# A gate table built in groups of eight tokens, each token as two split products on TensorE

**Trace summary.** The page is one execution under the profiler, slowest core; times in us unless marked ns, Lnnn a source line. Parts: engine busy times, 40 slices in busy tenths (PEclk is TensorE's granted clock), DMA queues, the critical chain, the costliest instruction groups (busy, mean ns, idle before and its releaser), DMA issues.

```text
span 1982.6 us, 28835 instructions
## 1 busy us (share of the span) xinstructions
PE 1953.1 (99%) x10195; PEld 1663.2 (84%) x10195; DVE 1643.4 (83%) x3148; ACT 976.4 (49%) x2043; POOL 800.4 (40%) x588
## 2 busy tenths in 40 slices
PE   8999999999999999999999999899999999999999
PEld 8977998987888888888888888688888888888887
DVE  3866345879999999999977776889999999899997
ACT  4266243323787787787877772232222222222221
POOL 0334110001333333433355555645555555555562
PEclk9999999999999999999999999999999999999999
DMA  6110312225789889989899999999999999999995
GB/s 265 43 35 1 138 53 106 72 94 192 260 309 317 315 300 319 316 298 301 306 363 378 377 383 406 368 365 396 397 406 404 406 400 406 406 401 400 400 398 225
DMA packets 203222, 581.27 MB, mean 293 GB/s; under 512 B 19920, under 2 KB 57168, under 8 KB 200912
## 3 DMA queue, kind: packets, MB, share of 16 engines
q0 software_dynamic: 73728, 268.47, 36.5%
q1 hardware_dynamic: 60048, 180.12, 24.3%
q10 hardware_dynamic: 69312, 130.97, 17.5%
HBM read 505.03 MB, written 74.45 MB: 292 GB/s over the span
## 4 chain that ended last, share of the span: by engine, by line
PE 66%; DVE 6%; DMA 2%; ACT 1%; issue 1%; ACTq 0%; SPq 0%; DVEq 0%
PE ps L334 20%; PE ps L335 20%; PE ps L336 20%; PE ps L1508 5%; DMA g_dram<-arena_a 1%; DMA arena_a<-in_uT 1%; DVE w_lo L1083 1%; DVE ring_b L1173 1%; DVE w_raw L1137 1%; DVE ring_c L1173 1%; DVE ring_a L1173 0%; DVE arena_b L1065 0%; DVE ua_lo L1083 0%; DVE arena_b L1062 0%; DVE y_final L1272 0%
## 5 line engine op out<-in xcount | busy, mean ns | idle before, releaser
L334 PE MATMUL ps<-v_hi_slots,w_lo 128*128 128x512 f32 x1024 | 399.7, 390 | 5.8 <-DVE w_lo L1211 5.8
L336 PE MATMUL ps<-v_hi_slots,w_lo 128*128 128x512 f32 x1024 | 399.3, 390 | 0.0
L334 PE MATMUL ps<-feat_hi,w_hi 128*128 128x512 f32 (+1 forms) x936 | 360.8, 385 | 5.7 <-DVE w_lo L1083 3.7
L335 PE MATMUL ps<-feat_lo,w_hi 128*128 128x512 f32 (+1 forms) x936 | 351.8, 376 | 0.0
L336 PE MATMUL ps<-feat_hi,w_lo 128*128 128x512 f32 (+1 forms) x936 | 351.4, 375 | 0.0
L711 ACT ACTIVATE w_lo<-arena_a 128x512 fp32r<-128x512 f32 x128 | 80.9, 632 | 495.4 <-PE ps L336 476.6
L821 POOL DMA_INDIRECT ring_a<-in_u_rows,expert_ids x86 | 115.9, 1348 | 337.0 <-DVE ring_a L1173 175.1
L334 PEld LDWEIGHTS ps<-v_hi_slots,w_lo 128*128 128x128 f32 x1024 | 192.9, 188 | 46.3 <-issue 6.2
L336 PEld LDWEIGHTS ps<-v_hi_slots,w_lo 128*128 128x128 f32 x1024 | 192.9, 188 | 40.1
L334 PEld LDWEIGHTS ps<-feat_hi,w_hi 128*128 128x128 f32 x936 | 177.0, 189 | 35.2 <-DVE w_lo L1083 4.6
L336 PEld LDWEIGHTS ps<-feat_hi,w_lo 128*128 128x128 f32 x936 | 176.5, 189 | 32.0
(11 more groups left out here) (223 smaller groups left out, 4468.8 us busy)
## 6 DMA issues: line engine op xcount, KB each, us to landing
arena_a<-in_v ACTq DMA_DIRECT2D x121, 512.0 KB, 7.4
w_raw<-in_uT SPq DMA_DIRECT2D x85, 512.0 KB, 6.2
g_dram<-arena_a ACTq DMA_DIRECT2D x64, 512.0 KB, 8.7
gel_dram<-arena_b ACTq DMA_DIRECT2D x120, 256.0 KB, 5.5
w_raw<-gel_dram SPq DMA_DIRECT2D x120, 256.0 KB, 7.5
arena_a<-in_uT SPq DMA_DIRECT2D x43, 512.0 KB, 6.5
w_raw<-in_w_all SPq DMA_DIRECT2D x16, 1024.0 KB, 5.5
arena_b<-g_dram SPq DMA_DIRECT2D x32, 512.0 KB, 10.3
```

What stands on the lines that cost most here:

```text
L334: nc.tensor.matmul(out, lh, rh, start=first, stop=False)
L335: nc.tensor.matmul(out, lh, rl, start=False, stop=False)
L336: return nc.tensor.matmul(out, ll, rh, start=False, stop=last)
```

**Timings so far.**

| | us |
|---|---|
| median of 3 | 1984.39 |
| the profiled execution's own time | 1984.46 |
| its span in the profile | 1982.6 |
| PE busy | 1953.1 (99%) |
| DVE busy | 1643.4 (83%) |
| ACT busy | 976.4 (49%) |

**Task.**

```
s = einsum('chpe,hpke->chpk', q, sk); sv, si = top_k(s, 16)
comb = sv[:, :, 0, :, None] + sv[:, :, 1, None, :]; cv, ci = top_k(comb, 16)
e = i1 * 128 + i2                    # i1, i2: the chosen keys
g = softmax(cv)
hid = einsum('cd,chkd->chk', xc, u[e])
a = gelu(hid) * g
out = einsum('chk,chkd->cd', a, v[e])
```

**Modification.** A group is eight tokens and there are 64 groups in the place of 128, over the same slabs. VectorE makes two plain one-hots for a group (by i1 and by i2) in two instructions of 128 x 1024. ScalarE waits for the one by i1 and scales it twice, by the gates' low part into another buffer and by their high part in place, in eight instructions each; it made the gated one-hot from iota alone before, in four and four for four tokens. TensorE makes two matmuls of float32r a token, high and low, in the place of one of float32. One-hots have two buffers in the place of four, h's accumulators three banks in the place of four, and the store of gates and some steps at the end of the loop are moved accordingly.

```diff
-SG = 4
+SG = 8
-        oh_2 = view(Wr_, 0, 4, SG, P)
-        oh_g = view(A_, 15360, 4, SG, P)
+        oh_2, oh_hi, oh_lo = (view(b, 0, 2, SG, P) for b in (oh2_, ohh_, Wl_))
+        gate_parts = [view(b, 0, 2, P) for b in parts_]
...
             def gated_one_hots(g):
-                t = g // 32
+                t = g // 16
                 act.wait_ge(par_ev, t + 1)
-                if g >= 4:
-                    act.wait_ge(g_mm, g - 3)
-                c = (g % 32) * SG
+                act.wait_ge(oh1_ok, g + 1)
+                c = (g % 16) * SG
                 for n in range(SG):
-                    nc.scalar.activation(oh_g[:, g % 4, n, :], iota[:, :], ACT.Abs, scale=-1.0,
-                                         bias=par[:, t % 2, 0, c + n:c + n + 1]).then_inc(oh1_ok, 1)
-                act.wait_ge(oh1_ok, SG * g + SG)
+                    nc.scalar.activation(oh_lo[:, g % 2, n, :], oh_hi[:, g % 2, n, :].bitcast(F32), ACT.Copy,
+                                         scale=gate_parts[t % 2][:, 1, c + n:c + n + 1].bitcast(F32)).then_inc(ohl_ok, 1)
+                act.wait_ge(ohl_ok, SG * g + SG)
                 for n in range(SG):
-                    ins = nc.scalar.activation(oh_g[:, g % 4, n, :], oh_g[:, g % 4, n, :], ACT.Relu, scale=-4.0,
-                                               bias=par[:, t % 2, 2, c + n:c + n + 1])
+                    ins = nc.scalar.activation(oh_hi[:, g % 2, n, :], oh_hi[:, g % 2, n, :].bitcast(F32), ACT.Copy,
+                                               scale=gate_parts[t % 2][:, 0, c + n:c + n + 1].bitcast(F32))
                 ins.then_inc(ohg_ok, 1)
...
-                nc.scalar.activation(gel[:, e % 3, :] if e < NK - CH else gel_kept[e - NK + CH], ps[:, e % 4, :],
+                nc.scalar.activation(gel[:, e % 3, :] if e < NK - CH else gel_kept[e - NK + CH], ps[:, e % 3, :],
...
             def one_hots(g):
-                t = g // 32
+                t = g // 16
                 dve.wait_ge(par_ev, t + 1)
-                if g >= 4:
-                    dve.wait_ge(g_mm, g - 3)
-                c = (g % 32) * SG
-                tt(oh_2[:, g % 4, :, :], iota[:, :].unsqueeze(1).to_broadcast([P, SG, P]),
-                   par[:, t % 2, 1, c:c + SG].unsqueeze(2).to_broadcast([P, SG, P]), ALU.is_equal
-                   ).then_inc(oh2_ok, 1)
+                if g >= 2:
+                    dve.wait_ge(g_mm, g - 1)
+                c = (g % 16) * SG
+                for hot, row, ok in ((oh_hi, 0, oh1_ok), (oh_2, 1, oh2_ok)):
+                    tt(hot[:, g % 2, :, :], iota[:, :].unsqueeze(1).to_broadcast([P, SG, P]),
+                       par[:, t % 2, row, c:c + SG].unsqueeze(2).to_broadcast([P, SG, P]), ALU.is_equal
+                       ).then_inc(ok, 1)
...
                 for n in range(SG):
-                    last = mm(ps[:, 4 + g % 2, n * P:(n + 1) * P], oh_2[:, g % 4, n, :], oh_g[:, g % 4, n, :],
-                              start=True, stop=True)
+                    out = ps[:, 3 + 2 * (g % 2) + n // 4, n % 4 * P:(n % 4 + 1) * P]
+                    mm(out, oh_2[:, g % 2, n, :], oh_hi[:, g % 2, n, :], start=True, stop=False)
+                    last = mm(out, oh_2[:, g % 2, n, :], oh_lo[:, g % 2, n, :], start=False, stop=True)
                 last.then_inc(g_mm, 1)
```

More of the change, by code:

```diff
@@ L141, in build @@
         vh_ = at("v_hi_slots", 24576 + 4096, 4096, F32R)
+        oh2_, ohh_ = at("one_hot_2", 12288, 2048, F32R), at("one_hot_hi", 24576 + 15360, 2048, F32R)
+        parts_ = [at("gate_parts_a", 24576 + 17408, 256, F32R), at("gate_parts_b", 48000 + 3584, 256, F32R)]
         vla_, vlb_ = at("v_lo_slots_a", 24576 + 8192, 2048, F32R), at("v_lo_slots_b", 24576 + 15360, 2048, F32R)
@@ L223, in build @@
         eq = view(B_, 3648, 4, TOPK, TOPK)
-        G_ps = [ps[:, b, :].rearrange("p (t i) -> p i t", i=P) for b in (4, 5)]
+        ps_flat = ps[:, :, :].rearrange("p b x -> p (b x)")
+        G_ps = [ps_flat[:, 512 * b:512 * b + SG * P].rearrange("p (t i) -> p i t", i=P) for b in (3, 5)]
         si_u = [view(b, 0, 4, 2, TOPK) for b in (iu, iu2)]
@@ L269, in build @@
         s_load = [sem(f"s_load{i}") for i in range(2)]
-        s_read, oh2_ok, oh1_ok, ohg_ok, g_mm, g_ev = (
-            sem(n) for n in ("s_read", "oh2_ok", "oh1_ok", "ohg_ok", "g_mm", "g_ev"))
+        s_read, oh2_ok, oh1_ok, ohl_ok, ohg_ok, g_mm, g_ev = (
+            sem(n) for n in ("s_read", "oh2_ok", "oh1_ok", "ohl_ok", "ohg_ok", "g_mm", "g_ev"))
         g_out = [sem(f"g_out{i}") for i in range(2)]
@@ L421, in load_gates @@
                              ).then_inc(G_in[c % 2], 16)
-            v_first = group_slab(8 * NBLK - 9) + 6
+            v_first = group_slab(4 * NBLK - 5) + 6
             for e in range(NK):
@@ L484, in w_split_hi @@
                 nc.scalar.activation(Wh[:, n % 2, :, :], Wr[:, n % 2, :, :], ACT.Copy).then_inc(w_hi, 1)
+            act.dma_start(vecs[:, :], io["vecs"]).then_inc(vec_in, 16)
             act.dma_start(xst[:, 0, :], io["xT"][:, 0, :]).then_inc(xt_in[0], 16)
-            act.dma_start(vecs[:, :], io["vecs"]).then_inc(vec_in, 16)
             act.wait_ge(w_half, 16)
@@ L677, in gated_one_hots @@
             def gated_one_hots(g):
-                t = g // 32
+                t = g // 16
                 act.wait_ge(par_ev, t + 1)
-                if g >= 4:
-                    act.wait_ge(g_mm, g - 3)
-                c = (g % 32) * SG
+                act.wait_ge(oh1_ok, g + 1)
+                c = (g % 16) * SG
                 for n in range(SG):
-                    nc.scalar.activation(oh_g[:, g % 4, n, :], iota[:, :], ACT.Abs, scale=-1.0,
-                                         bias=par[:, t % 2, 0, c + n:c + n + 1]).then_inc(oh1_ok, 1)
-                act.wait_ge(oh1_ok, SG * g + SG)
+                    nc.scalar.activation(oh_lo[:, g % 2, n, :], oh_hi[:, g % 2, n, :].bitcast(F32), ACT.Copy,
+                                         scale=gate_parts[t % 2][:, 1, c + n:c + n + 1].bitcast(F32)).then_inc(ohl_ok, 1)
+                act.wait_ge(ohl_ok, SG * g + SG)
                 for n in range(SG):
-                    ins = nc.scalar.activation(oh_g[:, g % 4, n, :], oh_g[:, g % 4, n, :], ACT.Relu, scale=-4.0,
-                                               bias=par[:, t % 2, 2, c + n:c + n + 1])
+                    ins = nc.scalar.activation(oh_hi[:, g % 2, n, :], oh_hi[:, g % 2, n, :].bitcast(F32), ACT.Copy,
+                                               scale=gate_parts[t % 2][:, 0, c + n:c + n + 1].bitcast(F32))
                 ins.then_inc(ohg_ok, 1)
             def gates_out(g):
-                b = g // 8
+                b = g // 4
                 act.wait_ge(g_mm, g + 1)
-                if g % 8 == 0 and b >= 2:
+                if g % 4 == 0 and b >= 2:
                     act.wait_ge(g_out[b % 2], 64 * (b // 2))
-                nc.scalar.activation(Gst[:, b % 2, :, (g % 8) * SG:(g % 8 + 1) * SG], G_ps[g % 2],
+                nc.scalar.activation(Gst[:, b % 2, :, (g % 4) * SG:(g % 4 + 1) * SG], G_ps[g % 2],
                                      ACT.Copy).then_inc(g_ev, 1)
@@ L714, in store_g @@
                 c0 = 4 * piece
-                act.wait_ge(g_ev, 8 * b + 8)
+                act.wait_ge(g_ev, 4 * b + 4)
                 act.dma_start(g_dram[c0:c0 + 4, :, b, :].rearrange("c p x -> p c x"),
@@ L720, in _ @@
             for e in range(NK):
-                if e == 126:
+                if e == 125:
                     a_split_hi(0)
@@ L738, in _ @@
                 for b in range(NBLK):
-                    if 0 <= e - group_slab(8 * b + 7) - 1 < 4:
-                        store_g(b, e - group_slab(8 * b + 7) - 1)
+                    if 0 <= e - group_slab(4 * b + 3) - 1 < 4:
+                        store_g(b, e - group_slab(4 * b + 3) - 1)
                 for g in groups_in(e):
@@ L745, in _ @@
                 for t in softmax_tiles:
-                    if max(softmax_step[t], 1) == e:
+                    if max(softmax_step[t], 2) == e:
                         exp_of(t)
@@ L1097, in topk_now @@
                         decode(p, keys_of(t, p, h // 4))
-                        if h == 7 and t == p == 0:
-                            u_split_lo(4)
+                        if h == 7 and t == 0:
+                            u_split_lo(4 + p)
                     if t >= DT:
@@ L1143, in take_params @@
                 if t >= 2:
-                    dve.wait_ge(ohg_ok, 32 * (t - 1))
+                    dve.wait_ge(ohg_ok, 16 * (t - 1))
+                steps.step(nc.vector.tensor_copy(gate_parts[t % 2][:, 0, :], ps[:, 7, 256:384]))
+                steps.did(tt(gate_parts[t % 2][:, 1, :], ps[:, 7, 256:384], gate_parts[t % 2][:, 0, :].bitcast(F32),
+                             ALU.subtract))
                 nc.vector.tensor_copy(par[:, t % 2, :, :],
-                                      ps[:, 6, 0:384].rearrange("p (a b) -> p a b", a=3)).then_inc(par_ev, 1)
```

(20 more changed lines are left out.)

**Forecast.** The prediction took the two-slab loop through ScalarE, VectorE and TensorE as the bound where the table is made: 7.1 us a slab, 105 x 0.55 or some 55 us more, little given back, hence 2036 us, range 1985 to 2075.

**After the run.** Slower: a run takes 7.5% more time than it did.

The changed kernel takes 2133.48 us (median of 4, 2127.97 to 2135.83) against 1983.67 us (median of 4, 1981.95 to 1987.4) of the kernel before in the same comparison: a ratio of 1.0749, 95% interval 1.0734 to 1.0763. It is 150 us slower. The profiled execution spans 2129.5 us.

What follows compares the result with a forecast made beforehand.

Steps and rivals of the forecast that it cites:

- The direction: Whole kernel: slower, 2036 us; chance 0.81 of slower by over 0.2%, 0.14 of faster by over 0.2%.
- the loop: Where the table is made: gelu, high part, low part, one-hot, sixteen scalings, then TensorE; 14.1 us for two slabs, against 13.1.
- TensorE's part: End of the two-slab loop: after the scalings TensorE still has the table and twelve matmuls of slab e+2, about 3.7 us.
- the last one: Spreading the loop over 105 slabs: slabs without a group relax it, 7.1 us a slab, some 55 us more.
- The price of the matmuls: TensorE's 1024 table matmuls, now single float32r: 0.06 to 0.11 us each, taking 0 to 50 us off TensorE.
- VectorE's load: VectorE's 128 compares go from 0.685 to about 1.2 us: 66 us more, about 7.0 us a slab while top-k runs.

**Why the prediction was wrong.**

**The main cause of the measured 150 us** is the new hand-over from VectorE to ScalarE in the middle of the loop: ScalarE's sixteen scalings of a group wait for a compare, which waits for VectorE's low part, which waits for ScalarE's own high part; TensorE then stands still ahead of the table and runs behind these holes at a lower clock. With that one dependency taken away and all the work kept (its table holds no gates), the kernel took 2028.4 us in place of 2133.5: 105 us, which hold the waits and the lower clock together. Another 36 us are VectorE's doubled compares, which show only when the hand-over is gone (1992.5 us with both away). 8 us are left unexplained.

**The direction and the loop were right.** I forecast slower by 52 us, by a chain from the end of one slab over gelu, high part, low part, compare and sixteen scalings to the table two slabs later, 14.1 us for two slabs. The trace has that chain, link by link, and where nothing disturbs it, it takes 13.8 to 13.9 us for two slabs (11 of 40 times). It was the right size by two errors that cancel. From a gelu's start at 730.3 us to the next table at 739.4 it takes 9.1 us, not 10.35: sixteen scalings take 4.9 us from start to end, not the 6.3 that sixteen durations of 0.39 add up to, since they overlap and the next starts 0.29 us after the last. The page before could have told: its row for such instructions has 152 of 391 ns in 48.7 us of busy time, 0.32 us each; so ScalarE's busy time is no sum of durations, unlike what the text under that page says. TensorE's part is 4.8 us (739.4 to 744.2), not 3.7: the table takes 1.8 us at full clock, where I had put 1.0, and the last matmul's own duration comes on top.

**The step that failed was the last one**, where I spread the loop over the slabs: "slabs without a group relax it, so I take 7.1 us a slab". From the first table to the last a slab took 8.0 us: 824.5 us for 103 slabs, where 7.1 gives 731. Of the 93 us between them 53 lie where a group follows the last after one slab, 40 where it follows after two:

- I did not ask what happens where groups stand in neighbouring slabs. TensorE alone needs 7.3 us from one table to the next there (the shortest and most frequent distance once ScalarE waited for no compare). But the two engines have a loop of their own, without TensorE: gelu, high part, low part, compare, scalings, 8.9 us, and only behind it does the next begin. 23 of 63 steps are of this kind, with a mean of 9.4 us: 23 x 2.3 is 53 us, of which 23 x 1.8, 41 us, is the loop itself.
- I held TensorE's clock constant. A hole of 1.4 us at 722.5 us was followed by matmuls at half the pace (0.43 us for 512 columns, 0.21 for 128) until 728.4. The granted clock from 504 to 1330 us was 0.94, where it had been 1.00. Added up over the matmuls of that stretch, the slower pace took some 48 us more than the full one would have, 27 of them in the steps of two slabs; with ScalarE waiting for no compare it was some 16. That this is a cost and not only time that would be waited away was shown by 320 useless matmuls put ahead of the waits: 73 us more work, the clock back at 0.96 to 0.98, and the kernel 14 us faster. How much of the 48 us would come back with the clock alone was not measured.
- I had VectorE take up the low part as soon as the high part was there. In 14 of the 40 steps of two slabs it came 0.5 to 3.0 us late, 26 us in all, behind other work of its own program (1.7 us at 745.7). With some 58 us of its compares cut it was still late in 14 steps, by 22 us in all, so the cut load is not the reason; moving this work was not tried.

The two last terms take the steps of two slabs from 13.9 us undisturbed to 15.5 in the median and 15.2 in the mean, where 7.1 us a slab gives 14.2: 40 x 1.0 is 40 us.

**The price of the matmuls** was left at 0 to 50 us of gain. It is 0: a float32r matmul of 128 columns with its own weights follows the last in 0.11 us, and a plain float32 one of these took two records of 0.11. Two slabs with eight tokens took 12.69 us before and 12.73 at the best after. The Trainium skill, "TensorE: Matmul & The Clock Gate", section "LDWEIGHTS (loading the stationary operand)", gives a weight load of 128 columns as about 128/1.2 ns, 0.107 us. The trace agrees in so far as a table's matmul, which brings new weights each time, follows the last in 0.11 us. That the load is what sets this pace is not shown: no run here separated it from the rest of the matmul.

**VectorE's load** was said to take a slab to 7.0 us while top-k runs. With the hand-over away VectorE was 98.7% busy from 504 to 1000 us, and its doubled compares cost 36 us, near the 32 us that 72 slabs at 7.0 in place of 6.55 us give. But with the hand-over in place, cutting the second compare was worth 4 us, as good as nothing: the two limits don't add up, and the larger hid the smaller.

**What to carry to other kernels.**

When a step of one engine becomes dependent on another in a loop, write down the whole round trip, with what stands ahead of each link in that engine's program, and look for rounds that close without the busiest engine. A longer lead gives time to a round through the engine that takes up the result, not to one that closes ahead of it: here it gave back 46 of 150 us, and taking away the dependency 105. Look too at what stands in an engine's program just ahead of a link of the round: here that, and not the engine's busy share, made the link late. A short hole in TensorE's work is to be priced with what its clock does behind it, and a saving in matmuls by the pace of the same shape, not by its columns.

**What the runs showed of the hardware.**

- Holes of 0.9 to 4.0 us, 31 of them in the 496 us from 504 to 1000 us of otherwise full TensorE work, went with a mean granted clock of 0.92; from 726.4 to 728.2 us, behind a hole of 1.4 us, it was 0.50, the level of 1.2 GHz.
- A matmul of 128 x 128 float32r that brings its own weights costs half of one of 128 x 512 (0.11 against 0.23 us), not a quarter.
- ScalarE's scaled copies of 128 x 128 have a duration of 0.39 us but follow each other in 0.29: eight in 2.45 us, sixteen in 4.9. A sum of durations is a quarter too much. The Trainium skill, "ScalarE: Activation LUTs", section "What ACT_TABLE_LOAD costs", has back-to-back activations overlap by about 93 ns; the trace agrees with its 0.09 us.
